# Transposes moved from TensorE to the DMA queues, the forget gate to ScalarE, and the output projection to an earlier place in the round

### What is the reference?

```python
h = rmsnorm(x, norm_pre_mix) * (1.0 + sc1) + sh1        # sc, sh, g from silu(c) @ w_ada
zq, zf, zi, zg, zu, zv = split(h @ w_in)                # six sections of 512
f = lb + (1.0 - lb) * sigmoid(zf); k = 1.0 - f; v = zi  # per head: S_t = diag(f_t) S_{t-1} + k_t v_t^T
# in blocks: b = cumsum(log f); qd = q*exp(b); kd = k*exp(-b)
# o = (qd kd^T, causal) v + qd S_start;  S = decay * S_start + k_end^T v
oa = rmsnorm(o, gnorm_w) * silu(zg)
v2 = layernorm(gelu(zv)); ob = gelu(zu) * (tril(w_spatial) @ v2 + b_spatial)   # chunks of 128
m = concat([oa, ob]) @ w_out
x = x + g1 * rmsnorm(m, norm_post_mix)
h2 = rmsnorm(x, norm_pre_ffn) * (1.0 + sc2) + sh2
x = x + g2 * rmsnorm((silu(h2 @ w_gate) * (h2 @ w_up)) @ w_down, norm_post_ffn)
```

### What does the change do?

TensorE's transposes of the keys (`kt`), of the mixed outputs (`tr`) and of the groups B, C and D (`trc`) are replaced by DMA transposes that SP issues. For B, C and D scale and shift are applied token-major, with rows that two new steps (`bc`) broadcast, and the groups go through in pairs of tiles. The per-channel factor of `oabT` is multiplied into `wO` once, in round 9. ScalarE does forget gate and key factor. ScalarE issues the loads of groups 2, 3 and A. From round 10 on, `wo` stands directly behind scores and spatial product, ahead of values, state step and outputs; the square, the rstd and the post norm that follow it move up on their engines too. The first FFN units of part 0 are four instead of three.

```diff
+EARLY = 10
+BY_DMA = [(p, q) for p in ("B", "C", "D") for q in range(2)]
...
         if m is not None:
-            out += [("sc", m), ("kt", m), ("spt", m)]
+            out += [("sc", m), ("spt", m)]
...
-        out += units[0:1]
+        if R >= 10:
+            out.append(("wo", x))
         if R == 21:
-            out.append(("kt", 0))
+            out += units[0:1]
         out += seqs[0:1]
         if v is not None:
             out.append(("zv", v))
...
+        if R == 20:
+            out.append(("bc", 1))
+        out += trc
+        if x is not None and R < 10:
             out.append(("wo", x))
...
-        if m is not None:
-            out.append(("tr", m))
-    out.append(("wo", 16))
...
-            def mixed_transposes(i):
-                take("tr", i)
-                e.wait_ge(*e_on.by(i))
-                e.wait_ge(*e_ob.by(i))
-                for c in range(8):
-                    i_ = e.transpose(out=bankb(b_of("tr", i))[:, c * 128:(c + 1) * 128], in_=oab[:, c * 128:(c + 1) * 128], identity=identb[:])
-                i_.then_inc(*e_tr.at(i))
-
             def project_out(i):
                 take("wo", i)
-                e.wait_ge(*e_oT.by(i))
+                e.wait_ge(*l_oT.by(i))
...
+            def spread(n):
+
+                take("bc", n)
+                e.wait_ge(*md_done(4 - n))
+                for c in range(8):
+                    i_ = e.matmul(pp[3][:, c * 128:(c + 1) * 128], lhsT=bc(Gs[:, 2 + n, c, 0:1], [[0, 128]]), rhs=ident[:], start=True, stop=True)
+                i_.then_inc(*e_bc.at(n))
...
                 e.activation(out=tb[:], in_=bank(b_of("f", g, h)), func=AF.Tanh, scale=0.5).then_inc(*e_th.at((g, h)))
...
+                e.wait_ge(*e_th.by((g, h)))
+                for hh, c0, w in heads_of(g, h):
+                    i_ = e.activation(out=fb[:, c0:c0 + w], in_=tb[:, c0:c0 + w], func=AF.Identity, scale=AB[:, 4 + hh:5 + hh], bias=AB[:, hh:hh + 1])
+                i_.then_inc(*e_f.at((g, h)))
...
-                src = bankb(b_of("tr", i))
-                e.activation(out=oabT_f[:, 0:512], in_=src[:, 0:512], func=AF.Copy, scale=gnh[:, 0:1])
-                e.activation(out=oabT_f[:, 512:1024], in_=src[:, 512:1024], func=AF.Copy).then_inc(*e_oT.at(i))
...
+                    for t in range(2):
+                        e.scalar_tensor_tensor(out=xa[:, t, :], in0=xa[:, t, :], scalar=rp[:, 1, 2 * p[1] + t:2 * p[1] + t + 1], in1=xa[:, 2, :], op0=ALU.mult, op1=ALU.mult).then_inc(*e_xs.at((p, t)))
...
+            def shift(p):
+                for t in range(2):
+                    e.wait_ge(*e_xs.by((p, t)))
+                    e.tensor_tensor(out=normed[t], in0=xa[:, t, :], in1=xa[:, 3, :], op=ALU.add).then_inc(*e_hv.at((p, t)))
...
                 if m is not None:
                     state(m)
-                if R == 21:
-                    scale("B")
                 if v is not None:
                     invert(*gh)
+                if R >= EARLY:
+                    post_norm("m", x)
                 if m is not None:
                     gated_outputs(m)
...
+            def pair_transposed(p):
+                if p == ("B", 0):
+                    e.wait_ge(*e_zu.by(16))
+                elif p == ("C", 0):
+                    e.wait_ge(*e_gu.by(last_unit[0, NJ - 1]))
+                for t in range(2):
+                    c0 = (2 * p[1] + t) * 128
+                    e.wait_ge(*(e_hb if p in BY_DMA[:-4] else e_hv).by((p, t)))
+                    e.dma_start(out=hT[:, HBUF[p[0]], :, c0:c0 + 128], in_=normed[t], transpose=True).then_inc(*l_h[t].at(p))
...
+            def keys_transposed(i):
+                e.wait_ge(*e_kf.by(i))
+                if i > 1:
+                    e.wait_ge(*e_ds.by(i - 1))
+                e.dma_start(out=ktok_of(i).rearrange("p (h k) -> p h k", h=4), in_=kf_of(i), transpose=True).then_inc(*l_kt.at(i))
+
+            def mixed_transposed(i):
+                e.wait_ge(*e_on.by(i))
+                e.wait_ge(*e_ob.by(i))
+                if i != 1:
+                    e.wait_ge(*e_wo.by(before(i)))
+                e.dma_start(out=oabT[:], in_=oab[:], transpose=True).then_inc(*l_oT.at(i))
...
+                if m is not None:
+                    mixed_transposed(m)
+                if R < 23:
+                    keys_transposed(R - 6)
```

More of the change, by code:

```diff
@@ L130, in pe_order @@
             out += [("gb", 0), ("q",) + gh]
-        if s < 5:
-            out += [("trc", NORM_OF_SLOT[s], c) for c in CBLOCKS.get(r, ())]
-        if x is not None and R < 24:
+        if R == 20:
+            out.append(("bc", 1))
+        out += trc
+        if x is not None and R < 10:
             out.append(("wo", x))
         if R == 21:
[L136 to L140, removed]
+            for u, q in zip(units[1:], seqs[1:]):
+                out += [u, q]
+        elif R > 21:
+            out += units[0:1]
+            for u, q in zip(units[1:], seqs[1:]):
+                out += [q, u]
         if v is not None:
@@ L147, in pe_order @@
             out.append(("zu", v))
+        if R == 19:
+            out.append(("bc", 0))
         out += [("adq",) + q for q in QUARTERS_AT.get(R, ())]
-        if m is not None:
-            out.append(("tr", m))
-    out.append(("wo", 16))
     for n, u in enumerate(REST):
@@ L249, in build_nc @@
         s0slot = [Gbc[:, 1, 0:512], Gbc[:, 1, 512:1024], gv[:], tg[:]]
-        s0bf = [lnb[:].bitcast(BF16)[:, k * 512:(k + 1) * 512] for k in range(2)]
+        s0bf = [hSb[:, k * 512:(k + 1) * 512] for k in range(2)]
         oabT_f = flat(oabT)
+        normed = [xa[:, t, :].bitcast(BF16)[:, 0:D] for t in range(2)]
         ktm = [lng[:].bitcast(BF16)[:, k * 512:(k + 1) * 512] for k in range(2)]
@@ L319, in build_nc @@
         slot_of = {b: n % NRING for n, b in enumerate(BLOCKS)}
-        l_xa = [Ev("ld_xa%d" % t, GROUP_NORMS, 16) for t in range(4)]
+        l_xa = [Ev("ld_xa%d" % t, ["0", "1"] + (BY_DMA if t < 2 else []), 16) for t in range(4)]
+        l_xb = [Ev("ld_xb%d" % t, ["2", "3", "A"], 16) for t in range(4)]
         l_xS = Ev("ld_xS", ["S1"], 16)
@@ L419, in build_nc @@
                 count[2] += 1
-            elif nm == "q" and key[1] == 1:
-                bs = [4 + key[2]]
+            elif nm == "q":
+                bs = [4 + key[2] if key[1] == 1 else 4]
             elif nm == "zv" and 1 <= key[1] <= 4:
                 bs = [3 + key[1]]
-            elif nm == "ds" and key[1] < 14 or nm == "tr" and 0 < key[1] < 14:
-                bs = [4]
             elif nm == "o":
@@ L508, in scores @@
                 i_.then_inc(*e_sc.at(i))
[L510 to L515, removed]
             def spatial(i):
@@ L695, in pe_program @@
                 else:
-                    {"sc": scores, "kt": key_transposes, "spt": spatial, "ds": state_step, "o": outputs, "tr": mixed_transposes,
-                     "wo": project_out, "gr": gate_rows, "dn": down}[nm](key[1])
+                    {"sc": scores, "spt": spatial, "ds": state_step, "o": outputs,
+                     "bc": spread, "wo": project_out, "gr": gate_rows, "dn": down}[nm](key[1])
         def act_program(e):
@@ L708, in act_program, with load_group @@
             junk_before = [None]
+            def load_group(p):
+                for t in range(4):
+                    i = FIRST[p] + t
+                    if p == "A":
+                        e.wait_ge(*x1_stored(i))
+                    e.dma_start(out=xa[:, t, :], in_=x1d[i] if p == "A" else xp_t[i - 1]).then_inc(*l_xb[t].at(p))
             def oi_copy():
@@ L757, in act_program, with heads_of @@
             fg = FG.index
+            def heads_of(g, h):
+                return [(hh, hh * 128, 128) for hh in range(4)] if g == 0 else [(h, 0, 512)]
             def forget(g, h):
@@ L869, in silu, with spread @@
                 e.activation(out=tf[n % 2][:, 0:w], in_=bank(fills["gu", u][0][0])[:, 0:w], func=AF.Silu).then_inc(*e_si.at(u))
+            def spread(n):
+                e.wait_ge(*e_bc.by(n))
+                e.activation(out=xa[:, 2 + n, :], in_=pp[3][:, :], func=AF.Copy).then_inc(*e_bcc.at(n))
             norm_squares("0")
@@ L895, in act_program @@
                 output_gate(i)
+            load_group("2")
             for R in ROUNDS:
@@ L927, in act_program @@
                     gate_rows_spread(0)
-                if x is not None and R < 24:
+                if R == 20:
+                    spread(1)
+                if x is not None and R < EARLY:
                     out_square("m", x)
+                if r == 3 and R > 8 and s + 1 in NORM_OF_SLOT:
+                    load_group(NORM_OF_SLOT[s + 1])
                 if R == 21:
-                    for c in range(4):
-                        modulate("B", c)
-                for n, (u, j) in enumerate(zip(units[1:], seqs[1:])):
-                    sequence(j)
-                    silu(u)
-                    if R == 21 and n == 0:
-                        for c in range(4, 8):
```

(121 more changed lines are left out.)

223 lines of the change are left out of this document (111 added, 112 removed).

### What does the profiler show before the change?

One profiled execution on the slowest core, in us unless ns is written; L12 is line 12 of the kernel. 1 busy time (PEld: TensorE's weight loads), 2 busy tenths in 40 slices (PEclk: granted clock), 3 DMA queues, 4 the chain that ended last, 5 costly groups with the idle time before them and its releaser, 6 DMA issues.

```text
span 975.7 us, 15912 instructions; the slowest of 8 cores (961.6 to 975.7 us)
## 1 busy us (share of the span) xinstructions
PE 856.2 (88%) x5104; PEld 437.7 (45%) x5104; DVE 395.0 (40%) x617; ACT 310.5 (32%) x647; POOL 428.5 (44%) x490
## 2 busy tenths in 40 slices
PE   0488877997998897798796999999999999999995
PEld 0333534554554453444342443444455555554442
DVE  1177368776867874556530321111222211121111
ACT  3123554454456454533222411123222111211010
POOL 4235566777787778524251462123222222201333
PEclk9889889999999998999998999999999999999998
DMA  9999982595251136959949999924248667701232
GB/s 177 156 153 190 163 159 47 93 215 94 65 188 52 44 130 110 162 130 176 201 69 214 117 158 138 95 87 184 104 86 81 66 66 71 73 9 44 107 109 87
DMA packets 158161, 113.89 MB, mean 117 GB/s; under 512 B 94577, under 2 KB 140785, under 8 KB 158082
## 3 DMA queue, kind: packets, MB, share of 16 engines
q0 software_dynamic: 124848, 49.82, 46.2%
q1 hardware_dynamic: 33234, 63.06, 19.9%
HBM read 139.86 MB, written 22.81 MB: 167 GB/s over the span
## 4 chain that ended last, share of the span: by engine, by line
PE 57%; DMA 14%; issue 10%; DVE 8%; POOL 7%; ACT 3%; POOLq 0%; SPq 0%; DVEq 0%; ACTq 0%
PE pp L456 37%; PE pp L624 15%; DMA wI<-w_in 4%; DMA tb<-w_gate 3%; DMA qk<-w_up 3%; DMA xa<-xp 2%; PE pp L646 2%; PE pp L487 2%; ACT junk L719 1%; POOL xr L1483 1%; DMA Gbc<-s 1%; DVE mt L1190 1%; DVE xa L1017 1%; DVE Pb L1060 1%; POOL fb L1407 1%
## 5 line engine op out<-in xcount | busy, mean ns | idle before, releaser
L456 PE MATMUL pp<-hT,qk 128*128 128x512 bf16 x880 | 203.0, 385 | 4.8 <-DMA qk<-w_up 1.9
L456 PEld LDWEIGHTS pp<-hT,qk 128*128 128x128 bf16 x880 | 85.7, 99 | 106.4 <-issue 15.2
L456 PE MATMUL pp<-wI,hT 128*128 128x512 bf16 x512 | 121.9, 394 | 11.5 <-DMA wI<-w_in 5.6
L1190 DVE SCALAR_TENSOR_TENSOR mt<-pp,rm,Gbc 128x1024 f32<-128x1024 f32 x34 | 43.5, 1280 | 155.0 <-POOL rm L1370 155.0
L719 ACT ACTIVATE junk<-pp 128x128 bf16<-128x128 f32 (+1 forms) x102 | 53.6, 525 | 161.3 <-PE pp L624 136.4
L1483 POOL TENSOR_TENSOR xr<-mt,xr 128x1024 f32<-128x1024 f32 x34 | 80.3, 2361 | 48.6 <-DVE mt L1190 48.6
L1368 POOL TENSOR_SCALAR rm<-ssm 128x1 f32<-128x1 f32 x34 | 7.7, 227 | 207.0 <-ACT junk L719 207.0
L1220 DVE TENSOR_TENSOR wI<-Pb,pp 128x512 bf16<-128x512 f32 x43 | 29.6, 688 | 142.2 <-ACT Pb L869 142.2
L1220 DVE TENSOR_TENSOR wI<-Pi,pp 128x512 bf16<-128x512 f32 x45 | 31.0, 688 | 135.0 <-ACT Pi L869 135.0
L456 PEld LDWEIGHTS pp<-wI,hT 128*128 128x128 bf16 x512 | 50.7, 101 | 75.7 <-issue 22.8
L1505 POOL DMA_DIRECT2D qk<-w_gate x33 | 29.9, 907 | 113.8 <-PE pp L456 113.7
(11 more groups left out here) (257 smaller groups left out, 1317.0 us busy)
## 6 DMA issues: line engine op xcount, KB each, us to landing
x1d<-xr SPq DMA_DIRECT2D x17, 512.0 KB, 3.3
xr<-x1d SPq DMA_DIRECT2D x17, 512.0 KB, 3.2
qk<-w_gate POOLq DMA_DIRECT2D x33, 256.0 KB, 9.3
xa<-xp SPq DMA_DIRECT2D x16, 512.0 KB, 13.0
xr<-xp SPq DMA_DIRECT2D x16, 512.0 KB, 9.6
xa<-x1d SPq DMA_DIRECT2D x16, 512.0 KB, 7.4
yp<-xr SPq DMA_DIRECT2D x16, 512.0 KB, 2.6
qk<-w_up POOLq DMA_DIRECT2D x22, 256.0 KB, 9.2
```

What stands on the lines that cost most here:

```text
L456: i_ = e.matmul(out, lhsT=lhs(kc), rhs=rhs(kc), start=(kc == 0), stop=(kc == 7))
L1190: e.scalar_tensor_tensor(out=mt[:], in0=pr[:, :], scalar=rm[:, 0:1], in1=Gbc[:, smp, :], op0=ALU.mult, op1=ALU.mult).then_inc(*e_mt.at((ki ...
```

### How long did it take before?

| | |
|---|---|
| time, median of 3 runs (lowest to highest) | 982.6 us (979.59 to 984.44) |
| the profiled execution: time, span | 977.38 us, 975.7 us |
| PE busy | 856.2 us (88%) |
| PE weight loads | 437.7 us (45%) |
| DVE busy | 395.0 us (40%) |
| ACT busy | 310.5 us (32%) |
| POOL busy | 428.5 us (44%) |
| PE busy, 165 to 270 us (rounds) | 94.34 of 105 us, granted clock 0.95 |
| PE busy, 440 to 475 us (last rounds) | 31.44 of 35 us, DMA share 1.07 |
| PE busy, 560 to 720 us (FFN) | 154.59 of 160 us, granted clock 1.00 |

### Did it help?

Run time went down by 0.88%.

The kernel after takes 972.08 us (median of 19 runs) against 980.75 us for the kernel before, run beside it; ratio 0.9912 with a 95% interval of [0.9885, 0.9939]. That is 8 to 9 us faster, where 24 us were forecast: a gain clear of the noise, but under the 2% from which a kernel is called faster.

The account below looks back on a forecast made before the run. TensorE was taken to bound the rounds, so work removed from it shortens them unless another engine then arrives last. Sum: 982.6 - 46 (gross gain) + 22 (stalls) = 959 us, range 934 to 988 us.

Parts of the forecast that it names:

- gross gain: TensorE's matmul rounds: removing key, mixed and B, C, D transposes saves about 46 us, after 3 us added for broadcast rows.
- idle time before the transposes: On TensorE: 4.5 us before key and 6.3 us before mixed transposes go, plus half of 10 us before group transposes.
- the new step that broadcasts a row: On TensorE: 16 added transposing matmuls for the broadcast rows, 3 us.
- 2 us of stall in each of eleven rounds, 22 us: At the output projection moved behind the next scores: 2 us waiting for the mixed transpose's DMA per round, 22 us.
- The landing of a transpose: Mixed transpose's DMA before the projection: 3.3 us going by plain stores, up to 9.6 us behind loads; 2 to 4 us stay.
- strongest way to the other side: Eleven rounds wait about 6 us each as transposes land in 9.6 us: 66 us, some 1,003 us; chance of slower 0.18.
- ScalarE loses as much copying as it takes on, and neither sets the end: Forget gate moves from GpSimd to ScalarE, which loses equal copying; neither engine sets the end, no time counted.
- B may cost a few us at round 22: Group B's chain of load, scale, shift and transpose at round 22: a few us; C and D hide behind down projections.

### Why was the prediction wrong?

**The main cause of the small gain: the change takes some 35 us of work and waits off TensorE, and three kinds of new waits, each in one or a few places, give 24.5 us of it back.** The waits are for the first key transpose, for the copies of the sample states, and for the mixed transposes beside a group load. With plain DMA copies standing in for the transposes and these three taken away (the first key transpose on TensorE, the sample states copied ahead of the Silus, group loads with an eighth of their columns), the kernel took 943.5 us, ratio 0.9575 [0.9504, 0.9647] to the kernel before; with the copies and the waits in place it took 968.0 us, 0.9873 [0.9813, 0.9933]; the change itself 972.1 us, 0.9912 [0.9885, 0.9939]. Some 3 us of the 36.6 us between 980.2 us, the kernel before beside that run, and 943.5 us may be due to the lighter loads alone: in the round of the first key transpose, lightening them gave 2.8 us on top of putting that transpose on TensorE.

**The gross gain, forecast as 46 us from the removed transposes: right in kind, 9 us or more too large.** The 46 us were 30 us of busy time and 16 us of idle time before the transposes. The busy time came nearly as forecast: 25.4 us less with the change (854.1 to 828.7 us, mean of the six cores of each trace that have every matmul record). The idle time did not come. Before the group transposes it stayed (31.9 us before 256, 34.2 us before 160), because most of it is one wait of 17.8 us at the start and not spread evenly, as the forecast had assumed. Even with the three waits away TensorE's time outside matmuls was only 4.4 us shorter than in the kernel before (110.1 against 114.5 us by such means), with some 19 us of waits for mixed copies, states and group B still in it on the slowest core. In addition the new step that broadcasts a row waited 5.6 us or more for VectorE's post norm, on every core; the forecast priced it at 3 us of matmuls and no wait.

**The step that failed: "2 us of stall in each of eleven rounds, 22 us", put down to the early place of the projection.** TensorE waited for a mixed transpose in five places only, 15.3 us on the slowest core and 7.1 us on the fastest, and 10.7 us of the 15.3 in one. In seven of the eleven rounds the transpose landed in 3.0 to 3.3 us on the slowest core, within the 4 us that it had. The 24.5 us that the three waits cost come close to the 22 us, but that is luck: nearly all of them lie in places that the forecast put at nothing. And the early place is what pays: with the copies as stand-ins and the projection put back behind the outputs in rounds 10 to 20 the gain was gone (ratio 0.9997 [0.9966, 1.0029]). TensorE then waits for VectorE's state update and normalised tiles instead of for mixed copies, and passes the same matmuls at a lower granted clock (0.93 against 0.97 from 230 to 360 us; 841.0 against 827.7 us busy). The forecast looked at what moves later, the gated outputs, and not at what the moved projection covers.

**The landing of a transpose was priced by its own rows and not by what is under way beside it; the key transposes were given no landing at all.** The first key transpose is issued at 111.7 us, and while it was under way 5.3 MB of loads moved: two token tiles on the same queue, `w_out` and a part of `w_ada` from GpSimd, and 2 MB of group 2, which the change had moved to ScalarE's queue. It landed in 23.6 us, where later key transposes take 2.4 us alone, and TensorE stood 15.4 us for it. With copies as stand-ins, this one transpose put back on TensorE made tile 2 start 12.2 us earlier and the end 7.9 us (ratio to the kernel before 0.9749 [0.9711, 0.9786]). The mixed transpose of round 11 met the 2 MB of group 3, took 15.7 us (8.9 to 15.7 us on the eight cores), and TensorE waited 10.7 us. With an eighth of the columns in the group loads the copy in its place landed in 3.2 to 8.4 us, and the ratio fell to 0.9693 [0.9653, 0.9733]. The forecast had the mechanism as its strongest way to the other side ("transposes land like the loads, in 9.6 us"), but as all eleven rounds or none. It is the rounds with a group load: 13.3 of the 15.3 us lie in two of them.

The Trainium skill, page "DMA: Bandwidth & Descriptors", section "Queues, rings and completion order", says that a DMA engine turns to each queue that has work in turn and changes queue at packet boundaries. The trace fits it, though its records do not give the order: the mixed transpose goes as 1,024 packets of 256 bytes, 64 for each of 16 engines if they share alike, and while it was under way in round 11 the packet records count 512 packets of 4 KB from ScalarE's queue, at 197 ns each. The Trainium skill, same page, section "Rules for kernel authors", says in its row on which transposes to keep apart that a transpose next to ordinary DMAs needs nothing. That row says nothing of the time, and for that this case shows 3.0 us alone and 15.7 us beside such a load.

**"ScalarE loses as much copying as it takes on, and neither sets the end": right on load, wrong on order.** ScalarE's busy time fell from 310.5 to 297.4 us. But in rounds 22 to 24 the change placed the copy of each sample state behind a Silu whose input TensorE was just finishing, and TensorE's next step waits for that copy: 1.4 us in nine places, and 0.9 us in one ahead of them. With the copies ahead of the Silus (and DMA copies for the transposes) the first down projection started 7.6 us earlier, and no tile up to the 15th moved by over 0.5 us. Busy shares could not show this; the two instruction orders, laid side by side, do.

**"B may cost a few us at round 22": right.** TensorE waited 5.4 us for the transposes of group B.

What stays open is how much of the missing gross gain each of the waits that were left in took; none of them was taken away alone.

### What carries over to other kernels?

A DMA that replaces work on the bottleneck engine is priced by what shares the queues at that moment: look for the big loads under way at each issue or soon behind it (here up to 7 us later), the first one above all, and keep that one on the engine or move the load. Price a moved block both ways, by what it delays and by the wait that it covers. And when a rewrite changes the order on an engine that is not the bottleneck, check each small operation that the bottleneck waits for: one that lands behind another's dependency costs the bottleneck time at each place (1.4 us here), at any busy share.

### What did the runs show of the hardware?

- DMA transposes from SBUF to SBUF of 128x1024 bf16 landed in 3.0 us and of 128x512 in 2.4 us with nothing beside them, nearly the same as plain copies in 256-byte pieces (2.9 and 2.3 us). Beside the load of group 3 the 256-byte packets on SP's queue took 77 ns each for transposes (21 ns alone) and 22 ns for copies (18 ns alone), and the landings were 15.7 and 12.4 us, each on the slowest core of its trace. Over all cores they were 8.9 to 15.7 and 8.0 to 15.1 us, so the dearer packets hardly show in the landing.
- Issuing a transpose takes SP 1.2 us (a copy 0.6 us), but it took 7.6 us for the key transpose issued 1.7 us after the late mixed one of round 11, and the next store was issued right behind it, at 211.7 us. The copy at the same place took 0.6 us.
- A wait cost TensorE more than its length. In the kernel after, the 16 matmuls of a projection took 4.91 us behind an idle time of 10.7 us and 3.62 us where no wait was ahead; with copies for the transposes, they took 5.30 us behind a wait of 2.8 us:

```profile
218.19 4.91 PE L465 MATMUL pp<-wO,oabT 128*128 128x512 bf16 x16 [10.70 <-DMA oabT<-oab]
```

```profile
290.33 5.30 PE L465 MATMUL pp<-wO,oabT 128*128 128x512 bf16 x16 [2.80 <-DMA oabT<-oab]
```

  The rows by stretch of the kernel after (start:end, length, busy time of PE, PEld, DVE, ACT and POOL, granted clock, DMA share, GB/s) show the first 2 us behind the long wait at 0.50 of the clock, the 1.2 GHz level, and a projection without a wait at 1.00:

```profile
218.20:220.20 2.00, 2.00 (x5) 0.71 (x6) 0.00 (x0) 0.00 (x0) 1.73 (x2) 0.50 1.72 144
220.20:222.80 2.60, 2.60 (x12) 1.16 (x11) 0.00 (x0) 0.00 (x0) 0.00 (x0) 0.87 1.27 289
...
275.90:279.50 3.60, 3.60 (x21) 1.71 (x19) 2.79 (x4) 1.59 (x3) 3.60 (x3) 1.00 0.13 48
```

  The late projection added 13.3 us to TensorE's busy time with the same 4,836 matmuls, so these are clock and not work; and in the three places named (behind waits of 0.9, 2.8 and 10.7 us) a wait ahead of a projection was paid in its own length and in 1.3 to 1.7 us more.
